# Stage boundaries of a two-layer hybrid decoder worked by token halves

## Chip, core and metric

One core of a Trainium2 chip. The metric is the device time of one execution in microseconds, as the median of the runs; lower is better.

## What is computed

The reference is a two-layer language model step over 520 tokens (512 of a prompt and 8 decode tokens), with 1024 features, all in fp32. Each layer is

```
x = x + 0.5 * rmsnorm(swiglu(rmsnorm(x, g0), wi, wo), g1)   # FFN, d_ff 2816
x = x + rmsnorm(mixer(rmsnorm(x, g2)), g3)                  # layer 0: attention + conv, layer 1: gated recurrence
x = x + 0.5 * rmsnorm(swiglu(rmsnorm(x, g4), wi, wo), g5)   # FFN
x = x + (p @ w_pe) * sigmoid(rmsnorm(x, g6) @ w_pg)         # "PLE"
```

so there are eight stages, numbered s = 0 to 7: FFN, mixer, FFN, PLE, and the same again. Every stage but the PLE ones ends in a product whose output y is normalised over all 1024 features (the statistic called post) before it is added to x. The new x is at once the input of the next stage, whose own normalisation (the statistic called pre) is applied to the products, after the matmul.

## The kernel before

**Layout.** Features lie on the 128 partitions in KC = 8 chunks, and the 520 tokens in the free dimension, in two halves of HALF = 260. A product of one 128-wide output tile over 8 chunks takes three matmuls for each chunk and half: the fp32 operands are each split into a high and a low part (`act_hi`, `act_lo`, `w_hi`, `w_lo`) and hi·hi, lo·hi and hi·lo are summed in PSUM. So a tile over 8 chunks is 48 matmuls of 128x128 by 260 columns. PSUM is used as four accumulators in turn (`acc`, ACCS = 4).

**Weights.** The weights are a stream of units of up to 2048 columns, in two slots. SP loads a unit into `raw` (line 477), ACT rounds it to `w_hi` (L634, in the FFN's loop L776), DVE makes `w_lo` = raw - `w_hi` (L964). A unit goes into the slot of the unit two places before it, so that ACT may write it only when TensorE has done the last tile of that unit (`REFILL`, `done`). The one exception is the unit that is loaded across a stage boundary (`across`): there POOL makes `w_lo`, in two parts of 1024 columns (L532).

**An FFN stage** runs over the hidden tiles in two parts, HID = (12, 10). In each part it makes hidden tiles, one unit of 2048 columns and two tiles (g and u) for each; DVE scales both out of PSUM (L1063), makes the next unit's `w_lo`, multiplies (L1068), ACT rounds to `hid_hi` (L704) and DVE takes the rest, `hid_lo` (L1073). Then come 8 output tiles, each its own unit of 12 or 10 chunks (1536 or 1280 columns), added into y. The order on DVE for a hidden tile is: both drains, the `w_lo` of the unit after next, product, `hid_lo`.

**A stage boundary** (`begin`, at s = 1, 2, 3, 5, 6, 7) is written out by hand on each engine.
- The output tiles 0 to 7 run one after the other over both halves. DVE drains each and adds up the squares that ACT makes; tile 7 is drained and squared by halves (L1081, L733).
- TensorE sums the squares over the features with a matmul by a constant (L1557, L1560), ACT takes the root (L679, L682), DVE the reciprocal by halves (L1025, L1027).
- Then for each of the 8 chunks, over all 520 tokens: DVE scales y (t, L1037), adds it to x (L1041), ACT rounds to `act_hi` (L666) and squares x (L671), DVE makes `act_lo` (L1017), POOL adds the square into `xsum` (L516).
- TensorE follows chunk by chunk with the first three tiles of the next stage at once (`k_outer`, L1513), the product with `act_lo` last in each chunk; before the last chunk it does the pre statistic (L1568). The fourth tile (`tile`, L1475) follows alone. DVE makes the pre reciprocal over 520 tokens (L1051) and drains the four tiles after it.
- In a PLE stage ACT rounds the second input p to `p_hi` (L693) between chunks 4 and 5, POOL makes `p_lo` (L541) after its last square, and the tiles that use them (`pe0` to `pe3`) follow straight behind the fourth tile.

## Time and profile before

| | us |
|---|---|
| median of 3 runs | 2273.6 |
| lowest and highest run | 2269.76, 2273.71 |
| span of the profiled execution | 2269.0 |
| TensorE busy in it | 2155.9 |
| DVE busy | 1142.8 |
| ACT busy | 696.5 |
| POOL busy | 214.6 |

The profiled execution is shown by its span, from its first to its last instruction; the median of the runs is 4.6 us above this span, and the lowest run 0.8 us. Times in rows of the timeline and of the chain count from the start of the span. A duration is that of an instruction from its start to its end, so that where an engine waits inside an instruction for a resource, the wait is in it. A matmul row that says x6 merges six.

### The profile page before, as it was taken

The page shows a single profiled execution, that of the slowest core. Times are in us where ns is not written, and L with a number is a line of the kernel's source. Part 1 is how long each engine was busy: PE and PEld are TensorE (multiplying, and loading weights), DVE is VectorE, ACT ScalarE, POOL GpSimd, SP SyncE. Part 2 cuts the span into 40 slices and gives each one's busy share as a digit, 9 for nine tenths or more (in the row PEclk, how much of TensorE's full clock was granted, in tenths as well). Part 3 has the DMA queues.
Part 4 walks back from the last instruction along what each step waited for, and adds up shares of the span by engine and source line. Part 5 has one row for each costly group of instructions (what it writes and reads, how often), then busy time and mean ns, then how long its engine had stood idle before and what let it go on. Part 6 is the DMA issues. An engine that isn't in the chain of part 4 may idle for free.

```text
span 2269.0 us, 39498 instructions
## 1 busy us (share of the span) xinstructions
PE 2155.9 (95%) x17060; PEld 2094.9 (92%) x17060; DVE 1142.8 (50%) x1271; ACT 696.5 (31%) x834; POOL 214.6 (9%) x170
## 2 busy tenths in 40 slices
PE   8999999799999899999989999999788899999988
PEld 8999999797868899999979999999788799999978
DVE  6433443854554743344476442443897764334365
ACT  4221222322333322122334221222355332222232
POOL 2000000401110200000043000000322200000021
PEclk9999999987979999999999999999999999999999
DMA  4222222231131222322222222222122222222221
GB/s 170 86 86 98 93 72 96 89 118 56 61 117 67 75 93 70 109 87 77 93 75 75 104 78 96 93 79 91 58 71 95 75 88 82 84 99 93 70 97 66
DMA packets 35726, 197.50 MB, mean 87 GB/s; under 512 B 4760, under 2 KB 5048, under 8 KB 19760
## 3 DMA queue, kind: packets, MB, share of 16 engines
q1 hardware_dynamic: 31680, 183.87, 23.4%
q0 software_dynamic: 3952, 12.28, 1.7%
q8 instruction: 70, 1.15, 0.2%
q14 instruction: 24, 0.20, 0.0%
HBM read 191.68 MB, written 4.46 MB: 86 GB/s over the span
## 4 chain that ended last, share of the span: by engine, by line
PE 86%; DVE 10%; ACT 2%; issue 1%; POOL 0%; DMA 0%; POOLq 0%; DVEq 0%; ACTq 0%
PE acc L1475 77%; PE acc L1513 3%; DVE t L1037 2%; DVE x L1041 2%; DVE act_lo L1017 2%; PE acc L1670 1%; PE acc L1744 1%; DVE w_lo L964 1%; PE acc L1628 1%; PE acc L1710 1%; ACT w_hi L634 1%; PE acc L1730 0%; DVE rs_post L1025 0%; POOL xsum L516 0%; DVE rs_post L1027 0%
## 5 line engine op out<-in xcount | busy, mean ns | idle before, releaser
L1475 PE MATMUL acc<-act_hi,w_hi 128*128 128x260 f32 x3464 | 702.2, 284 | 7.5 <-DVE w_lo L964 6.2
L1475 PE MATMUL acc<-act_hi,w_lo 128*128 128x260 f32 x3464 | 700.4, 284 | 0.0
L1475 PE MATMUL acc<-act_lo,w_hi 128*128 128x260 f32 x3464 | 699.6, 284 | 0.0
L1475 PEld LDWEIGHTS acc<-act_hi,w_hi 128*128 128x128 f32 x3464 | 536.4, 189 | 12.4 <-DVE w_lo L964 9.1
L1475 PEld LDWEIGHTS acc<-act_hi,w_lo 128*128 128x128 f32 x3464 | 535.6, 189 | 0.5
L1475 PEld LDWEIGHTS acc<-act_lo,w_hi 128*128 128x128 f32 x3464 | 534.8, 189 | 0.5
L964 DVE TENSOR_TENSOR w_lo<-raw,w_hi 128x2048 fp32r<-128x2048 f32 (+4 forms) x189 | 380.7, 2014 | 190.1 <-ACT w_hi L634 110.0
L634 ACT ACTIVATE w_hi<-raw 128x2048 fp32r<-128x2048 f32 (+3 forms) x131 | 205.8, 1571 | 363.4 <-PE acc L1475 353.1
L1475 PE MATMUL acc<-hid_hi,w_lo 128*128 128x260 f32 x1408 | 283.0, 282 | 0.0
L1475 PE MATMUL acc<-hid_lo,w_hi 128*128 128x260 f32 x1408 | 283.0, 282 | 0.0
L1475 PE MATMUL acc<-hid_hi,w_hi 128*128 128x260 f32 x1408 | 282.8, 282 | 0.0
L1063 DVE TENSOR_TENSOR us<-acc,rs_pre 128x520 f32<-128x520 f32 x88 | 61.5, 699 | 345.2 <-PE acc L1475 345.2
L1475 PEld LDWEIGHTS acc<-hid_lo,w_hi 128*128 128x128 f32 x1408 | 216.8, 188 | 0.0
L1475 PEld LDWEIGHTS acc<-hid_hi,w_hi 128*128 128x128 f32 x1408 | 216.7, 188 | 0.0
L1475 PEld LDWEIGHTS acc<-hid_hi,w_lo 128*128 128x128 f32 x1408 | 216.6, 188 | 0.0
L776 ACT ACTIVATE w_hi<-raw 128x2048 fp32r<-128x2048 f32 x64 | 122.7, 1918 | 226.6 <-PE acc L1475 226.6
L532 POOL TENSOR_TENSOR w_lo<-raw,w_hi 128x1024 fp32r<-128x1024 f32 x12 | 30.5, 2565 | 1601.3 <-ACT w_hi L634 1601.3
L1513 PE MATMUL acc<-act_hi,w_hi 128*128 128x260 f32 x456 | 75.9, 306 | 64.6 <-ACT act_hi L666 63.1
L704 ACT ACTIVATE hid_hi<-us 128x520 f32 (+1 forms) x88 | 56.4, 641 | 248.4 <-DVE us L1068 248.4
L1513 PEld LDWEIGHTS acc<-act_hi,w_hi 128*128 128x128 f32 x456 | 66.5, 207 | 67.8 <-issue 67.2
L701 ACT ACTIVATE gs<-gs 128x520 f32<-128x520 f32 x88 | 56.4, 641 | 155.1 <-DVE gs L1063 155.1
L1073 DVE TENSOR_TENSOR hid_lo<-us,hid_hi 128x520 f32 (+1 forms) x88 | 61.6, 700 | 83.2 <-ACT hid_hi L704 83.2
(232 smaller groups left out, 1824.8 us busy)
## 6 DMA issues: line engine op xcount, KB each, us to landing
raw<-in_weights SPq DMA_DIRECT2D x122, 1024.0 KB, 4.8
raw<-in_weights SPq DMA_DIRECT2D x32, 768.0 KB, 4.2
raw<-in_weights SPq DMA_DIRECT2D x32, 640.0 KB, 3.9
ring<-in_k_pages POOLq DMA_DIRECT2D x16, 256.0 KB, 3.5
ring<-in_v_pages POOLq DMA_DIRECT2D x16, 256.0 KB, 3.4
raw<-in_weights SPq DMA_DIRECT2D x12, 256.0 KB, 6.4
x<-in_x SPq DMA_DIRECT2D x8, 260.0 KB, 7.2
out_y<-x SPq DMA_DIRECT2D x8, 260.0 KB, 2.0
```

Of the source, the lines that this page charges most:

```text
L634: nc.scalar.activation(w_hi[slot][:, 0:size], raw[slot][:, 0:size], ACT.Copy).then_inc(hi_ready, 1)
L701: nc.scalar.activation(gs[e][:, :], gs[e][:, :], ACT.Silu).then_inc(silu_ready, 1)
L704: nc.scalar.activation(hid_hi[:, j, :] if isinstance(j, int) else hid_hi[:, j, :].rearrange("p a n -> p (a n)"), us[e][:, :], ACT.Copy).th ...
L776: nc.scalar.activation(w_hi[slot][:, :], raw[slot][:, :], ACT.Copy).then_inc(hi_ready, 1)
L964: nc.vector.tensor_tensor(w_lo[slot][:, 0:size], raw[slot][:, 0:size], w_hi[slot][:, 0:size].bitcast(F32), ALU.subtract).then_inc(lo_ready, 1)
L1017: nc.vector.scalar_tensor_tensor(out=act_lo[:, c, :], in0=x[:, c, :], scalar=pre_gain(s, c), in1=act_hi[:, c, :].bitcast(F32), op0=ALU.mul ...
L1037: nc.vector.scalar_tensor_tensor(out=t[c % 2][:, :], in0=y[:, c, :], scalar=post_gain(s, c), in1=rs_post[:, :], op0=ALU.mult, op1=ALU.mult)\
L1041: nc.vector.tensor_tensor(x[:, c, :], x[:, c, :], t[c % 2][:, :], ALU.add).then_inc(x_ready, 1)
L1063: nc.vector.tensor_tensor(two(out[:, :]), acc[a][:, :, 0:HALF], two(rs_pre[:, :]), ALU.mult)\
L1073: nc.vector.tensor_tensor(pick(hid_lo), us[e][:, :], pick(hid_hi).bitcast(F32), ALU.subtract)\
L1475: ins = nc.tensor.matmul(a[0:width, half, 0:HALF], w[slot][:, at:at + width], m[:, half * HALF:(half + 1) * HALF], start=first and n == 0, ...
L1513: ins = nc.tensor.matmul(accs[n][:, half, 0:HALF], w[unit % 2][:, at:at + P], part[:, half * HALF:(half + 1) * HALF], start=start, stop=stop)
```

## The change

The plan of jobs and the hand-written boundaries are redone on all engines.
- **Hidden parts.** HID is (14, 8). The output product of the first part is 8 tiles over 14 chunks (`part0` to `part7`, 1792 columns each); that of the second part is 8 tiles over 8 chunks, in four units of two tiles and 2048 columns, as in the mixers.
- **Last four output tiles.** Tiles 0 to 3 run as before. Tiles 4 and 5 run together over the first half of the tokens (job `out45.0`), then 6 and 7 (`out67.0`), then 4 and 5 over the second half (`out45.1`) and 6 and 7 (`out67.1`). The post statistic is two jobs, one for each half; `post0` runs inside `out45.1`, before its sixth chunk.
- **First four input tiles.** They are four jobs of two tiles and one half: `first0.0`, `first1.0` (first half), `first0.1`, `first1.1` (second half). `post1` runs inside `first0.0`, before its seventh chunk, `pre0` inside `first0.1`, before its second, `pre1` inside `first1.1`, before its third.
- **Vector work.** t, the addition to x, `act_hi`, the square, `act_lo` and POOL's addition each run over 260 tokens, first for all chunks of the first half, then for those of the second; the reciprocals of pre are by halves too. The drains of the two-tile jobs take both tiles' halves in one instruction of 520 columns.
- **Weights.** The first unit of the next stage takes the slot of tiles 4 and 5, which is free only when `out45.1` has ended; ACT rounds it and DVE makes its `w_lo` within `begin`. The second unit's two parts are rounded by ACT between chunks and split by POOL between its additions.
- **PLE.** POOL issues the load of p once `out67.1` has ended; ACT makes `p_hi` at the end of `begin`, behind the rounding of the unit that follows `first1.1`.

The core of the diff (the same idea on every engine):

```
-HID = (12, FT - 12)
+HID = (14, FT - 14)
...
+        if s % 4:
+            pl.add_job(f"{s}.post1")
+            pl.add_job(f"{s}.first0.0")
+            pl.add_job(f"{s}.first1.0")
+            pl.add_job(f"{s}.pre0")
+            pl.add_job(f"{s}.first0.1", units[0])
+            pl.add_job(f"{s}.pre1")
+            pl.add_job(f"{s}.first1.1", units[1])
+            return
...
+            pl.add_unit(f"{s}.out{m}", (*what, k0, KC, [col(m, 2)]))
+        for m in range(4):
+            pl.add_job(f"{s}.out{m}", f"{s}.out{m // 2 * 2}")
+        pl.add_job(f"{s}.out45.0")
+        pl.add_job(f"{s}.out67.0")
+        pl.add_job(f"{s + 1}.post0")
+        pl.add_job(f"{s}.out45.1", f"{s}.out4")
+        pl.add_job(f"{s}.out67.1", f"{s}.out6")
...
+            def begin(s):
+                add_half(s, 0, 1)
+                across_split(s, 0)
+                add_half(s, 0, 2)
+                add_half(s, 0, 3)
+                across_split(s, 1)
+                for c in range(4, KC):
+                    add_half(s, 0, c)
+                for c in range(1, KC):
+                    add_half(s, 1, c)
...
+                    if s % 4 == 3:
+                        wait_job(pool, f"{s - 1}.out67.1")
+                        pool.dma_start(p_raw[:, :, :], p_d[s // 4]).then_inc(p_loaded, 16)
+                    begin(s)
...
+            def across_half(s, part):
+                n = across(s)
+                size = PLAN.units[n][2]
+                if part:
+                    wait_job(act, f"{s - 1}.out67.1")
+                else:
+                    act.wait_ge(raw_loaded[n % 2], 16 * (n // 2) + 16)
+                    act.wait_ge(slot_half_free, POSTS.index(s) + 1)
+                at = slice(part * size // 2, (part + 1) * size // 2)
+                nc.scalar.activation(w_hi[n % 2][:, at], raw[n % 2][:, at], ACT.Copy)\
+                    .then_inc(hi_ready if part else across_hi, 1)
+            def begin(s):
+                root(f"{s}.post0", rs_post, 0)
+                done(f"{s - 1}.out45.1")
+                square_pair(s - 1, "out45.1")
+                for c in (0, 1):
+                    high_half(s, 0, c)
+                    square_half(s, 0, c)
+                across_half(s, 0)
+                for c in (2, 3):
+                    high_half(s, 0, c)
+                    square_half(s, 0, c)
+                across_half(s, 1)
+                high_half(s, 0, 4)
+                square_pair(s - 1, "out67.1")
+                for c in (5, 6, 7):
+                    high_half(s, 0, c)
+                for c in (4, 5, 6, 7):
+                    square_half(s, 0, c)
+                root(f"{s}.post1", rs_post, 1)
+                for c in range(KC):
+                    high_half(s, 1, c)
+                    square_half(s, 1, c)
+                    if c == 4:
+                        root(f"{s}.pre0", rs_pre, 0)
+                done(f"{s}.first0.1")
+                root(f"{s}.pre1", rs_pre, 1)
+                done(f"{s}.first1.1")
+                if s % 4 == 3:
+                    act.wait_ge(p_loaded, 16 * (s // 4 + 1))
+                    nc.scalar.activation(p_hi[:, :, :], p_raw[:, :, :], ACT.Copy).then_inc(ph_ready, 1)
             def hidden(s, j, jobs, e, unit_hi):
-                g, u, tile = jobs
-                act.wait_ge(drained[g % ACCS if isinstance(g, int) else g[0]],
-                            g // ACCS + 1 if isinstance(g, int) else g[1])
...
+            def first_drain(s, u, half):
+                name = f"{s}.first{u}.{half}"
+                wait_job(dve, name)
+                src, rs = tile_of(J[name]), both(rs_pre, half)
+                if IS_FFN(s):
+                    ins = nc.vector.tensor_tensor(half_of(gu[u], half), src, rs, ALU.mult)
+                elif s == S_AB:
+                    ins = nc.vector.scalar_tensor_tensor(out=half_of(q[:, 2 * u:2 * u + 2, :], half), in0=src,
+                                                         scalar=HD ** -0.5, in1=rs, op0=ALU.mult, op1=ALU.mult)
+                else:
+                    out = lru_v if s == S_C else sig
+                    ins = nc.vector.tensor_tensor(half_of(out[:, 2 * u:2 * u + 2, :], half), src, rs, ALU.mult)
+                drains(ins, name)
...
+            def begin(s):
+                invert(f"{s}.post0", rs_post, 0)
+                dve.wait_ge(half_made, 1)
+                out_pair(s - 1, "out45.1")
+                scale_half(s, 0, 0)
+                scale_half(s, 0, 1)
+                join_half(s, 0, 0)
+                join_half(s, 0, 1)
+                done(f"{s - 1}.out45.1")
+                low_half(s, 0, 0)
+                add_pair(s - 1, "out45.1")
+                for c in range(2, KC):
+                    scale_half(s, 0, c)
+                    low_half(s, 0, c - 1)
+                    join_half(s, 0, c)
+                    if c == 4:
+                        out_pair(s - 1, "out67.1")
+                    if c == 6:
+                        add_pair(s - 1, "out67.1")
+                low_half(s, 0, KC - 1)
+                invert(f"{s}.post1", rs_post, 1)
+                scale_half(s, 1, 0)
+                for c in range(KC):
+                    join_half(s, 1, c)
+                    if c < KC - 1:
+                        scale_half(s, 1, c + 1)
+                    low_half(s, 1, c)
+                    if c == 4:
+                        invert(f"{s}.pre0", rs_pre, 0)
+                        first_drain(s, 0, 0)
+                    if c == 6:
+                        first_drain(s, 1, 0)
+                invert(f"{s}.pre1", rs_pre, 1)
+                first_drain(s, 0, 1)
+                done(f"{s}.first0.1")
+                first_drain(s, 1, 1)
+                done(f"{s}.first1.1")
...
+            def out_pair(s, pair):
+                name = f"{s}.{pair}"
+                half, at = int(pair[-1]), 6 if pair.startswith("out67") else 4
+                out = half_of(y[:, at:at + 2, :], half)
+                wait_job(dve, name)
+                drains(nc.vector.tensor_tensor(out, tile_of(J[name]), out, ALU.add) if IS_FFN(s) else
+                       nc.vector.tensor_copy(out, tile_of(J[name])), name)
...
+            def add_pair(s, pair):
+                half, e = int(pair[-1]), pair.startswith("out67")
+                dve.wait_ge(ysq_ready, KC * POSTS.index(s + 1) + 5 + e + 2 * half)
+                for i in range(1 if e else 2):
+                    dve.wait_ge(ysum_added, ysum_count(s + 1, 3 + 2 * e + 3 * half + i))
+                    nc.vector.tensor_tensor(cols(ysum, half), cols(ysum, half), cols(ysq[e], i), ALU.add)\
+                        .then_inc(ysum_added, 1)
...
+            def half_pair(name, unit, half, chunks, inp, wait_hi=None, wait_lo=None, before=None, after=None):
+                accs = claim(J[name])
+                for i, c in enumerate(chunks):
+                    if before is not None:
+                        before(i)
+                    hi, lo = inp(c)
+                    hi, lo = cols(hi, half), cols(lo, half)
+                    for k, (w, part, wait) in enumerate(((w_hi, hi, wait_hi), (w_lo, hi, None), (w_hi, lo, wait_lo))):
+                        if wait is not None:
+                            wait(i)
+                        for n in range(2):
+                            at = (2 * c + n) * P
+                            ins = nc.tensor.matmul(accs[:, n, 0:HALF], w[unit % 2][:, at:at + P], part,
+                                                   start=i == 0 and k == 0, stop=i == len(chunks) - 1 and k == 2)
+                    if after is not None and i < len(chunks) - 1:
+                        after(i, ins)
+                ins.then_inc(acc_ready, 1)
+            def last_pairs(s, inp):
+                n = U[f"{s}.out4"]
+                wait_unit(n)
+                half_pair(f"{s}.out45.0", n, 0, range(KC), inp)
+                wait_unit(n + 1)
+                half_pair(f"{s}.out67.0", n + 1, 0, range(KC), inp)
+                half_pair(f"{s}.out45.1", n, 1, range(KC), inp,
+                          before=lambda i: post(s + 1, 0) if i == 5 else None)
+                half_pair(f"{s}.out67.1", n + 1, 1, range(KC), inp,
+                          after=lambda i, ins: ins.then_inc(slot_half_free, 1) if i == 3 else None)
+            def begin(s, names, units):
+                n = U[f"{s}.{units[0]}"]
+                hi = lambda half: lambda c: pe.wait_ge(acth_ready, act_count(s, half, c))
+                lo = lambda half: lambda c: pe.wait_ge(actl_ready, act_count(s, half, c))
+                def across_ready(c):
+                    if c == 0:
+                        pe.wait_ge(across_hi, POSTS.index(s) + 1)
+                        pe.wait_ge(across_lo, POSTS.index(s) + 1)
+                    if c == 4:
+                        wait_unit(n + 1)
+                wait_unit(n)
+                half_pair(f"{s}.first0.0", n, 0, range(KC), act_in, hi(0), lo(0),
+                          before=lambda i: post(s, 1) if i == 6 else None)
+                half_pair(f"{s}.first1.0", n + 1, 0, range(KC), act_in, before=across_ready)
+                half_pair(f"{s}.first0.1", n, 1, range(KC), act_in, hi(1), lo(1),
+                          before=lambda i: pre_half(s, 0) if i == 1 else None)
+                half_pair(f"{s}.first1.1", n + 1, 1, range(KC), act_in,
```

## Rows read from the trace of the kernel before

**Rows 1.** The page: TensorE's busy time, and the chain that ended last.
```profile
PE 2155.9 (95%) x17060; PEld 2094.9 (92%) x17060; DVE 1142.8 (50%) x1271; ACT 696.5 (31%) x834; POOL 214.6 (9%) x170
...
PE 86%; DVE 10%; ACT 2%; issue 1%; POOL 0%; DMA 0%; POOLq 0%; DVEq 0%; ACTq 0%
```

**Rows 2.** Busy time by stretch: an FFN's loops, then three of six boundaries.
```profile
core 0: us, PE busy (x) PEld busy (x) DVE busy (x) ACT busy (x) POOL busy (x), PEclk, DMA share, GB/s
...
32.00:395.00 363.00, 363.00 (x3027) 363.00 (x3027) 148.89 (x147) 96.97 (x91) 0.00 (x0) 1.00 0.26 90
...
394.94:430.50 35.56, 23.44 (x157) 21.38 (x157) 32.11 (x29) 14.23 (x22) 18.27 (x13) 0.86 0.13 40
730.74:766.50 35.76, 23.30 (x158) 21.02 (x158) 32.43 (x29) 14.37 (x23) 16.62 (x9) 0.86 0.08 30
1129.37:1165.50 36.13, 23.07 (x156) 21.02 (x155) 31.00 (x29) 16.32 (x24) 19.51 (x11) 0.86 0.15 54
```

**Rows 3.** What TensorE waited for, over the span: total, times, longest.
```profile
PE acc L1513 <- ACT act_hi L666: 63.1, 7, 9.2
PE acc L1513 <- DVE act_lo L1017: 16.4, 25, 0.7
```

**Rows 4.** Timeline of the boundary at s = 1: start, us, what.
```profile
391.13 2.29 DVE L964 TENSOR_TENSOR w_lo<-raw,w_hi 128x2048 fp32r<-128x2048 f32 x1 [1.11 <-ACT w_hi L634]
...
395.09 0.76 DVE L1081 TENSOR_TENSOR y<-acc,y 128x260 f32<-128x260 f32 x2 [1.67 <-PE acc L1475]
395.61 0.73 ACT L733 ACTIVATE ysq<-y 128x260 f32<-128x260 f32 x2 [3.00 <-DVE y L1081]
...
396.83 0.48 ACT L679 ACTIVATE rs_post<-acc,eps 128x260 f32<-128x260 f32 x1 [0.48 <-PE acc L1560]
...
397.34 1.78 DVE L1025 RECIPROCAL rs_post<-rs_post 128x260 f32<-128x260 f32 x1 [1.49 <-ACT rs_post L679]
...
399.04 1.72 DVE L1027 RECIPROCAL rs_post<-rs_post 128x260 f32<-128x260 f32 x1
399.62 5.09 POOL L532 TENSOR_TENSOR w_lo<-raw,w_hi 128x1024 fp32r<-128x1024 f32 x2 [377.19 <-ACT w_hi L634]
...
405.31 0.73 ACT L666 ACTIVATE act_hi<-x,params 128x520 fp32r<-128x520 f32 x1 [5.76 <-DVE x L1041]
...
406.29 1.64 PE L1513 MATMUL acc<-act_hi,w_hi 128*128 128x260 f32 x6 [9.06 <-ACT act_hi L666]
...
410.32 0.92 PE L1513 MATMUL acc<-act_hi,w_hi 128*128 128x260 f32 x6
```

**Rows 5.** The same boundary: DVE and POOL over the chunks, and the pre statistic.
```profile
406.60 0.75 DVE L1017 SCALAR_TENSOR_TENSOR act_lo<-x,params,act_hi 128x520 fp32r<-128x520 f32 x1
...
407.27 0.75 DVE L1037 SCALAR_TENSOR_TENSOR t<-y,half_norm,rs_post 128x520 f32<-128x520 f32 x1
...
408.05 1.86 POOL L516 TENSOR_TENSOR xsum<-xsum,xsq 128x520 f32<-128x520 f32 x1 [3.34 <-ACT xsq L671]
408.05 0.70 DVE L1041 TENSOR_TENSOR x<-x,t 128x520 f32<-128x520 f32 x1
408.67 1.80 DVE L1017 SCALAR_TENSOR_TENSOR act_lo<-x,params,act_hi 128x520 fp32r<-128x520 f32 x1
...
414.30 1.30 POOL L516 TENSOR_TENSOR xsum<-xsum,xsq 128x520 f32<-128x520 f32 x1 [2.66 <-ACT xsq L671]
414.31 1.85 DVE L1041 TENSOR_TENSOR x<-x,t 128x520 f32<-128x520 f32 x1
...
424.42 3.54 DVE L1017 SCALAR_TENSOR_TENSOR act_lo<-x,params,act_hi 128x520 fp32r<-128x520 f32 x2
...
427.45 1.14 PE L1568 MATMUL acc<-xsum,mean_of 128*128 128x260 f32 x4 [0.17 <-POOL xsum L516]
```

**Rows 6.** DVE and ACT behind the last hidden tile of stage 0.
```profile
337.65 0.70 DVE L1063 TENSOR_TENSOR us<-acc,rs_pre 128x520 f32<-128x520 f32 x1 [5.07 <-PE acc L1475]
339.02 1.49 DVE L964 TENSOR_TENSOR w_lo<-raw,w_hi 128x1280 fp32r<-128x1280 f32 x1 [0.67 <-ACT w_hi L634]
...
341.89 0.70 DVE L1073 TENSOR_TENSOR hid_lo<-us,hid_hi 128x520 fp32r<-128x520 f32 x1 [0.78 <-ACT hid_hi L704]
...
337.70 1.28 ACT L634 ACTIVATE w_hi<-raw 128x1280 fp32r<-128x1280 f32 x1 [4.45 <-PE acc L1475]
```

**Rows 7.** The PLE boundary at s = 3, and the chain behind its fourth tile.
```profile
1150.49 1.06 ACT L693 ACTIVATE p_hi<-p_raw 128x1040 fp32r<-128x1040 f32 x1
...
1162.38 2.40 POOL L541 TENSOR_TENSOR p_lo<-p_raw,p_hi 128x1040 fp32r<-128x1040 f32 x1
...
1165.77 5.72 PE acc L1475 x48
1171.49 0.62 issue
...
1173.82 1.90 ACT w_hi L634
```

More of the change, by code:

```diff
@@ L372, in two, with half_of, both @@
             return ap.rearrange("p (a n) -> p a n", a=2)
+        def half_of(ap, half):
+            return ap[:, :, half * HALF:(half + 1) * HALF]
+        def both(ap, half):
+            return cols(ap, half).unsqueeze(1).broadcast_to([P, 2, HALF])
         def acc_of(name):
@@ L736, in ffn, with out_squares @@
+            def out_squares(s):
+                for m in range(4):
+                    squares(s, m)
+                if POSTS.index(s + 1):
+                    act.wait_ge(table_set, POSTS.index(s + 1))
+                nc.scalar.activation(table_use[:, :], eps[:, :], ACT.Sqrt).then_inc(table_set, 1)
+                square_pair(s, "out45.0")
+                square_pair(s, "out67.0")
             def ffn(s):
@@ L778, in attention @@
             def attention(s):
-                for m in range(4):
-                    done(f"{s}.q{m}")
                 act.wait_ge(f_z, 1)
@@ L854, in attention @@
                     nc.scalar.activation(act_hi[:, c, :], q[:, c, :], ACT.Copy).then_inc(mixh_ready, 1)
-                for m in range(KC):
-                    squares(s, m, m % 2, f"{s}.out{m}")
-                    done(f"{s}.out{m}")
+                out_squares(s)
             def recurrent(s):
@@ new lines, in outputs @@
+            def outputs(s):
+                for m in range(4):
+                    name = f"{s}.out{m}"
+                    wait_job(dve, name)
+                    out = two(y[:, m, :])
+                    drains(nc.vector.tensor_tensor(out, tile_of(J[name]), out, ALU.add) if IS_FFN(s) else
+                           nc.vector.tensor_copy(out, tile_of(J[name])), name)
+                    if m:
+                        add_square(s, m)
+                    done(name)
+                for pair in ("out45.0", "out67.0"):
+                    out_pair(s, pair)
+                    add_pair(s, pair)
```

413 lines of the change are left out of this document (200 added, 213 removed).

## The prediction

> **What bounds the kernel now.** I read the page first: TensorE is busy 95% of the span and has 86% of the chain that ended last [rows 1]. An FFN's loops leave it no gap: 363.0 us busy of 363.0, 0.12 us for a matmul [rows 2]. So only its gaps can be won, and each of the six boundaries has one: of 35.6 to 36.1 us between the last output tile and the fourth input tile, 12 to 13 are idle, and the mean granted clock is 0.86 in the three that are shown, and the other three are like them [rows 2]. By the waits, 63.1 us of the idle time stand before the first `act_hi`, the longest 9.2, and 16.4 before the `act_lo` of single chunks [rows 3]. Those are the two targets of the change.
>
> The engine columns of the same stretches matter more: DVE is busy 32.1 of 35.6 us [rows 2]. The timeline shows with what. A 520-column operation takes 0.70 to 0.75 us and the next starts 0.62 to 0.67 after it [rows 5]. But where POOL is adding, one takes 1.80: `act_lo` starts at 408.67, while POOL's addition runs to 409.91, and ends at 410.47. At 414.31 the addition to x waits in the same way, and at 408.05 it is POOL's that is longer, 1.86 for 1.30, behind a DVE operation started with it [rows 5]. So these two-input operations of DVE and POOL's run one at a time, and the two make one queue. (The Trainium skill, "GPSIMD Engine Reference", § 1 Specifications, says that POOL shares its SBUF interfaces with VectorE, with contention for DVE instructions with two SBUF inputs; by that, splitting work into halves frees nothing, and the rows agree.) From the end of the last output tile at 394.94 the queue ends with the last `act_lo` at 427.96, 33.0 us later [rows 5]; the eight chunks take 3.1 us each, where TensorE needs 2.16 for three tiles. The boundary is bound by this queue, not by the latency at its head.
>
> **The change, part by part.** I count from E, the end of the last output tile (now of `out67.1`).
>
> *TensorE's own work* is unchanged in number: 192 matmuls for the last four tiles and 192 for the first four, 23 us each at 0.12.
>
> *What is won.* `out67.0` ends 96 matmuls and `post0` before E: 11.5 + 0.9 = 12.4. `post0`, before the sixth chunk, ends at E-7.7; root 0.48 and a half reciprocal 1.70 [rows 4] follow: DVE can begin scaling at E-5.4. Before, the half reciprocals ended 5.8 after the last tile (400.76 [rows 4]). That is 11 us earlier, and `act_hi` 0 will stand ready at E. The first wait of 9.1 goes.
>
> *What the queue now holds.* Half operations do not appear from SBUF in the trace. Two drains of 260 columns took 0.76 together, 0.44 of it the first [rows 4], so 0.32 apart; from 520 columns (0.62 and 0.67), less 260 at the 1.04 ns a column between the 520 and the 2048-column operation (0.70, 2.29), come 0.35 and 0.40. I take these, 1.15 for a half chunk's three; lower bound 1.0, upper 1.3 (the full latency). (The Trainium skill, "VectorE: DVE Perf Modes", § The TRN2 errata, has a fixed cost of an instruction, and (N+151)/0.96 ns for an fp32 tensor_tensor; it speaks against halves. The 520-column row agrees, 699 against 0.70. By it the 24 added operations would cost 3.8 us a boundary where my spacings give 2.9.) POOL: 1.30 for 520 and 2.40 for 1040 columns [rows 5, 7], so 0.75 for 260.
> 1. From E-5.4 to E-1.0: drain of `out45.1` 0.7, four half operations 1.5, and the `w_lo` of the first unit, 2.2. Before, that `w_lo` (2.29 at 391.13 [rows 4]) lay in DVE's idle time ahead of the boundary; its slot is now free only when `out45.1` ends. It is ready 1 us before TensorE needs it, so it costs only the queue.
> 2. To E+3.3: POOL's first addition 0.75, the first part of the second unit's `w_lo` 2.5 (5.09 for two [rows 4]), two additions of post squares 0.7, `act_lo` 0.
> 3. Six rounds of the first half. Within a round `act_lo` waits for `act_hi`, which is not started until x is: 0.43 for x, 0.51 for ACT's half (0.73 less 260 columns at 0.83 ns; 1.28 against 1.90 for 1280 and 2048 columns [rows 4, 6, 7]) and 0.06 between, against 0.35 and 0.4 of DVE's own work, so 0.25 idle, 1.4 a round, 8.4. Two POOL additions between, 1.6; the second part of `w_lo` 2.5; a post addition 0.35; the last `act_lo` 0.3. To E+16.4.
> 4. `post1`'s root stands on ACT behind squares 4 to 7, which go at the pace of POOL's additions (0.75 each, three of them): DVE idle 2.3; reciprocal 1.75, scaling 0.5. To E+21.0.
> 5. Eight rounds of the second half: 11.2, five POOL additions in their way 3.9, the reciprocal of `pre0` 1.75 and two drains 1.4, which before came after the last `act_lo`. To E+39.2.
>
> So the last `act_lo` comes 39.2 after E instead of 33.0. The 11 us won at the head are spent on work moved into the queue (`w_lo` 2.2, drains and additions 2.4, `pre0` with two drains 3.2), on 24 more instructions (2.9), POOL's halves (1.4), and the idle of rounds and root (about 5).
>
> 6. Behind it TensorE has `first1.1`: 48 matmuls 5.8, `pre1` 0.5, so E+45.6; in most boundaries the next unit's `w_lo` is later: `pre1` at E+41.4 (square 0.4, addition 0.75, statistic 0.6 [rows 4, 5]), root, reciprocal, drain and `w_lo` 0.5 + 1.75 + 0.7 + 2.3, so E+46.7. Before, the fourth tile ended at 35.6 + 5.7 = 41.3 [rows 2, 7]. **+5.4** at s = 2, 5, 6. At s = 1 the next unit is that of the 8-wide tile f, its split is short, and it is `first1.1` that counts: **+4.3**.
>
> *PLE, s = 3 and 7.* Before, `p_hi` (1.06) is made between chunks 4 and 5 and `p_lo` (2.40) is done at 1164.8, 6.7 us before the fourth tile ends; the tiles on p follow 0.6 later [rows 7]. Now ACT first rounds the unit freed by `first1.1`, 1.90 after its end [rows 7], then p; DVE's `w_lo` of that unit, 2.29, is ahead of POOL's `p_lo` in the queue: 1.9 + 2.3 + 2.4 = 6.6 after `first1.1`, at E+51.9 against E+42.8. **+9.1** each. Nothing lies between on TensorE, so nothing hides it.
>
> *FFN's second part, four times.* The last `hid_lo` came 4.95 us after the last hidden tile (337.64 to 342.59), and the tenth chunk of the output tile needs it at 9 x 0.72 = 6.5 [rows 6]: hidden. With 8 chunks it is needed at 5.0, and ACT's and DVE's split ahead of it grow from 1280 to 2048 columns: 1.28 to 1.90 and 1.49 to 2.29. It comes at 6.4. **+1.4** each. DVE, SP's loads and the first part (14 chunks, more slack) stay hidden: 149 us DVE in 363 [rows 2].
>
> **Sum.** 3 x 5.4 + 4.3 + 2 x 9.1 + 4 x 1.4 = 44.3 us, on the span of 2269.0: 2313. The median of the runs stands 4.6 above that span, so **2318**.
>
> Bounds for one boundary: with half operations at 1.0 and POOL's at 0.65, 16 x 0.15 + 12 x 0.1 = 3.6 less, so +1.8; at 1.3 and 0.85, 3.6 more. Over six boundaries that is 22 us either way: 2296 to 2340.
>
> **The rivals.**
> - **The halves interleave freely** (faster). The additions of POOL fall into DVE's reciprocals, drains and waits for ACT, and those waits are filled. This takes up to 3.9 + 1.6 of additions, 3.5 of rounds, 2.3 of the root: 11 us of each boundary. Six times 11 against 44 give -22: 2252. It decides from 7.4 us a boundary on. For it speaks that DVE has free time of its own between 394.94 and 400; against it, that both additions in the rows ran beside a waiting DVE or waited for it [rows 5]. 12%.
> - **Only the waits vanish** (slower, less). ACT keeps up (5 us a boundary): 44 - 30 = 14, 2288. What speaks for it is that I know no half-round from the trace; the costs at PLE and FFN stay, as they hang on nothing of this. 18%.
> - **The clock falls more.** In the second half TensorE works 0.72 us in rounds of 2.2, less dense than now. After the idle 9 us the first six matmuls took 1.64 where later ones take 0.92 [rows 4], and the mean is 0.86 of 2.4 GHz, so part ran at 1.2. If all of `first1.1` ran at the lower level, 5.8 us more a boundary and 35 in all: 2352; at 2 us each, 2330. Slower by over 2340: 8%.
> - **The forecast**, 2300 to 2340: 58%. About no change, between these: 4%.
>
> That the change does not do what it says can be left out: the order of each engine is written out by hand.
>
> **How the numbers follow.** The likeliest case gives 2318. The range reaches to the middle rival's low side and the clock's: 2282 to 2338. A measurement of this kernel tells about 0.2%, 4.5 us. Faster by more: 12% and a little of the neighbours, 0.13. Within: 0.05. Slower: 0.82.
>
> **What the profile would show.** Right: no wait of 9 us before the first `act_hi`; instead gaps of some 1.4 us per chunk before `act_lo` or `act_hi` in both `first0` jobs; DVE busy through the boundary; 46 us from the last output tile to the end of the first four; one gap of 5 us or more before `pe0`; one of 1.4 in the eighth chunk of each FFN's `out0`. Wrong: half rounds under 1.5 us, POOL's additions beside reciprocals only, `w_lo` of the next unit ready before `first1.1` ends.

## The result and the profile after

The changed kernel takes 2321.28 us (median of 4 runs, 2319.32 to 2321.76), against 2272.1 for the kernel before: a ratio of 1.0221, interval 1.0204 to 1.0238. It is slower by 49 us; 2318 was forecast. The span of its profiled execution is 2320.1, 51.1 more than before, where the forecast added 44.3.

The page after, its first part and the chain by engine, beside [rows 1]:

```profile
PE 2194.0 (95%) x17060; PEld 2125.3 (92%) x17060; DVE 1148.1 (49%) x1417; ACT 712.8 (31%) x920; POOL 208.8 (9%) x212
...
PE 80%; DVE 12%; ACT 4%; issue 2%; POOL 1%; DMA 0%; POOLq 0%; SPq 0%; DVEq 0%; ACTq 0%
```

TensorE has as many matmuls as before, and 38 us more in which it is busy. That is no added work: a matmul takes longer at the lower clock (0.22 us instead of 0.12 in this trace). DVE has 146 more instructions. TensorE's share of the chain fell from 86 to 80%.

What TensorE waited for, over the whole span, beside [rows 3]:

```profile
PE acc L1748 <- ACT act_hi L749: 47.9, 48, 3.4
PE acc L1748 <- DVE act_lo L1164: 16.6, 10, 2.4
PE acc L1647 <- POOL p_lo L596: 13.3, 2, 6.6
PE acc L1685 <- ACT act_hi L724: 10.0, 1, 10.0
...
PE acc L1647 <- DVE hid_lo L1244: 5.7, 4, 1.4
```

The six waits of 9 us are gone, as the change meant. The one large wait in the fourth row, 10.0 us, is at the start of the program. In their place stand 48 waits for single half chunks of `act_hi`, eight in each boundary, and ten for `act_lo`: 64.5 us in the boundaries, where before there were 54.5 for `act_hi` (63.1 less 8.6 at the start) and 16.4. The two waits for `p_lo` (6.6 each) and the four for `hid_lo` (1.4 each) are new.

The boundaries by stretch, from E, the end of `out67.1`, to the first matmul behind the first four tiles, for s = 1, 2 and 3, and the first matmuls of the PLE's `pe0`. The granted clock, as a share of 2.4 GHz, is the column before the last two. From the same event to the same event the kernel before took 41.4, 41.5 and 42.9 us ([rows 2] end before the fourth tile). At s = 1 the fifth input tile starts at 445.46 already, so this boundary is 45.2.

```profile
core 0: us, PE busy (x) PEld busy (x) DVE busy (x) ACT busy (x) POOL busy (x), PEclk, DMA share, GB/s
400.28:445.62 45.34, 34.93 (x204) 31.63 (x203) 33.75 (x54) 14.79 (x34) 17.47 (x23) 0.77 0.15 48
739.17:785.17 46.00, 33.78 (x203) 30.27 (x201) 35.93 (x55) 17.45 (x35) 14.15 (x15) 0.81 0.13 46
1145.37:1197.13 51.76, 34.12 (x202) 30.54 (x200) 38.16 (x55) 21.96 (x41) 19.20 (x18) 0.78 0.21 67
...
1197.13:1200.50 3.37, 3.37 (x15) 3.37 (x16) 0.36 (x1) 0.00 (x0) 0.00 (x0) 0.50 0.18 74
```

Two rounds of the first half at s = 1 and the start of a third show the queue. A round is what DVE does for one half chunk: `act_lo`, the addition to x of the next one, the scaling of the one after it. Times are starts:

```profile
404.87 0.49 DVE L1164 SCALAR_TENSOR_TENSOR act_lo<-x,params,act_hi 128x260 fp32r<-128x260 f32 x1 [0.18 <-ACT act_hi L749]
...
405.23 0.75 POOL L554 TENSOR_TENSOR xsum<-xsum,xsq 128x260 f32<-128x260 f32 x1 [2.83 <-ACT xsq L756]
...
405.28 0.99 DVE L1158 TENSOR_TENSOR x<-x,t 128x260 f32<-128x260 f32 x1
...
406.85 0.49 DVE L1164 SCALAR_TENSOR_TENSOR act_lo<-x,params,act_hi 128x260 fp32r<-128x260 f32 x1 [0.18 <-ACT act_hi L749]
...
406.87 0.80 PE L1748 MATMUL acc<-act_hi,w_hi 128*128 128x260 f32 x2 [0.94 <-ACT act_hi L749]
...
408.14 2.35 POOL L566 TENSOR_TENSOR w_lo<-raw,w_hi 128x1024 fp32r<-128x1024 f32 x1 [0.20 <-ACT w_hi L769]
408.15 0.69 DVE L1253 TENSOR_TENSOR y<-acc,y 128x520 f32<-128x520 f32 x1
...
408.76 2.03 DVE L1151 SCALAR_TENSOR_TENSOR t<-y,half_norm,rs_post 128x260 f32<-128x260 f32 x1
```

POOL's addition takes 0.75 us and DVE's addition to x, started 0.05 after it, 0.99 instead of 0.42. The round from `act_lo` to `act_lo` is 1.98 (404.87 to 406.85), while TensorE needs 0.72 for its six matmuls at the upper clock. When POOL splits 1024 columns, scaling a half chunk takes 2.03 instead of 0.48. A drain from PSUM that started with POOL's instruction took its usual 0.69. Not every round is held up: over the six boundaries, 38 of 96 additions to x took over 0.6 us. And a round that no addition of POOL holds up still takes 1.41 (`act_lo` at 421.17 and 422.58), with 0.18 in which DVE waits for ACT's `act_hi`.

The half reciprocal of `post1`, and the later end of the same boundary:

```profile
417.83 1.78 DVE L1146 RECIPROCAL rs_post<-rs_post 128x260 f32<-128x260 f32 x1 [2.34 <-ACT rs_post L744]
...
436.56 0.49 DVE L1164 SCALAR_TENSOR_TENSOR act_lo<-x,params,act_hi 128x260 fp32r<-128x260 f32 x1 [0.58 <-ACT act_hi L749]
...
440.64 0.69 PE L1720 MATMUL acc<-xsum,mean_of 128*128 128x260 f32 x2
...
441.88 1.78 DVE L1146 RECIPROCAL rs_pre<-rs_pre 128x260 f32<-128x260 f32 x1 [4.84 <-ACT rs_pre L744]
```

The last `act_lo` ends at 437.05, 36.8 us after the last output tile; it was 33.0 [rows 5]. The statistic `pre1` was done 4.3 after it, where 2.2 was forecast, since the matmuls up to there ran at the lower clock (0.43 for two, 0.24 once the clock was up again at 441). DVE is busy 33.8 us of the boundary's 45.3 (32.1 of 35.6 before the fourth tile in the kernel before [rows 2]): it waits 2.34 for the root of `post1`, 4.84 for that of `pre1`, and 3.0 for `act_hi` in twelve rounds.

### The profile page after: what moved, and what is told of

Read it like the earlier page. It is cut to its first block, busy times and chain, and to the rows that moved or that the text cites. A ratio compares the mean times of both kernels' runs of the same rounds, so it can differ in the third digit from the quotient of the medians.

```text
span 2320.1 us, 39701 instructions
## 1 busy us (share of the span) xinstructions
PE 2194.0 (95%) x17060; PEld 2125.3 (92%) x17060; DVE 1148.1 (49%) x1417; ACT 712.8 (31%) x920; POOL 208.8 (9%) x212
## 4 chain that ended last, share of the span: by engine, by line
PE 80%; DVE 12%; ACT 4%; issue 2%; POOL 1%; DMA 0%; POOLq 0%; SPq 0%; DVEq 0%; ACTq 0%
PE acc L1647 68%; PE acc L1748 5%; PE acc L1685 3%; DVE x L1158 3%; ACT act_hi L749 2%; DVE act_lo L1164 2%; DVE w_lo L1075 1%; PE acc L1903 1%; PE acc L1977 1%; DVE t L1151 1%; DVE rs_post L1146 1%; ACT w_hi L689 1%; PE acc L1943 1%; DVE rs_pre L1146 1%; DVE ysum L1269 1%
## 5 line engine op out<-in xcount | busy, mean ns | idle before, releaser
L1647 PE MATMUL acc<-act_lo,w_hi 128*128 128x260 f32 x3272 | 660.1, 283 | 0.0
L1075 DVE TENSOR_TENSOR w_lo<-raw,w_hi 128x2048 fp32r<-128x2048 f32 (+3 forms) x173 | 376.7, 2177 | 178.8 <-ACT w_hi L689 98.9
L1231 DVE TENSOR_TENSOR gu<-acc,rs_pre 128x520 f32<-128x520 f32 x168 | 116.7, 697 | 353.8 <-PE acc L1647 353.8
L1647 PE MATMUL acc<-hid_hi,w_hi 128*128 128x260 f32 x1152 | 232.4, 283 | 5.7 <-DVE hid_lo L1244 5.7
L1647 PE MATMUL acc<-hid_hi,w_lo 128*128 128x260 f32 x1152 | 232.0, 283 | 0.0
L1647 PE MATMUL acc<-hid_lo,w_hi 128*128 128x260 f32 x1152 | 231.3, 282 | 0.0
L1647 PEld LDWEIGHTS acc<-hid_hi,w_hi 128*128 128x128 f32 x1152 | 177.4, 188 | 6.6 <-DVE hid_lo L1244 6.6
L1647 PEld LDWEIGHTS acc<-hid_hi,w_lo 128*128 128x128 f32 x1152 | 177.3, 188 | 0.0
L1748 PE MATMUL acc<-act_hi,w_hi 128*128 128x260 f32 x480 | 121.1, 338 | 49.8 <-ACT act_hi L749 47.9
L554 POOL TENSOR_TENSOR xsum<-xsum,xsq 128x260 f32<-128x260 f32 x84 | 63.9, 761 | 983.2 <-ACT xsq L756 980.6
L814 ACT ACTIVATE hid_hi<-gu 128x520 f32 (+1 forms) x88 | 56.2, 639 | 253.5 <-DVE gu L1239 253.5
L1748 PE MATMUL acc<-act_lo,w_hi 128*128 128x260 f32 x480 | 110.4, 315 | 16.6 <-DVE act_lo L1164 16.6
```

The source lines that it names most:

```text
L554: nc.gpsimd.tensor_tensor(cols(xsum, half), cols(xsum, half), cols(xsq[c % 2], half), ALU.add)\
L814: nc.scalar.activation(hid_hi[:, j, :] if isinstance(j, int) else hid_hi[:, j, :].rearrange("p a n -> p (a n)"), us[e], ACT.Copy).then_inc ...
L1075: nc.vector.tensor_tensor(w_lo[slot][:, 0:size], raw[slot][:, 0:size], w_hi[slot][:, 0:size].bitcast(F32), ALU.subtract).then_inc(lo_ready, 1)
L1231: nc.vector.tensor_tensor(two(out), acc[a][:, :, 0:HALF], two(rs_pre[:, :]), ALU.mult)\
L1647: ins = nc.tensor.matmul(a[0:width, half, 0:HALF], w[slot][:, at:at + width], m[:, half * HALF:(half + 1) * HALF], start=first and n == 0, ...
L1748: ins = nc.tensor.matmul(accs[:, n, 0:HALF], w[unit % 2][:, at:at + P], part, start=i == 0 and k == 0, stop=i == len(chunks) - 1 and k == 2)
```

## The experiments

The theory under test: DVE and POOL form one queue across a boundary, and its length sets the time; beside it stand two separate costs, `p_lo` and `hid_lo`. The rival: the latency at the head of a boundary, or the round trip to ACT (from the addition to x over `act_hi` to `act_lo`), sets it. Ratios are to the kernel before, run on the same chip.

| kernel | us | ratio, interval |
|---|---|---|
| changed | 2321.28 | 1.0221, 1.0204 to 1.0238 |
| p_early | 2299.41 | 1.0122, 1.0101 to 1.0142 |
| hid_first | 2314.40 | 1.0201, 1.0173 to 1.0230 |
| root_early | 2313.44 | 1.0197, 1.0168 to 1.0226 |
| three | 2287.80 | 1.0077, 1.0059 to 1.0095 |
| add2_after | 2290.16 | 1.0081, 1.0061 to 1.0101 |
| three_add2 | 2266.45 | 0.9977, 0.9965 to 0.9989 |
| add2_before | 2239.97 | 0.9870, 0.9853 to 0.9886 |
| part_late | 2270.18 | 0.9997, 0.9984 to 1.0010 |
| pe_stat | 2249.71 | 0.9913, 0.9896 to 0.9931 |
| pe_stat_late | 2247.01 | 0.9895, 0.9879 to 0.9912 |
| pe_stat_both | 2250.03 | 0.9914, 0.9894 to 0.9934 |

**p_early.** On ACT, in the second half's loop:

```
                     if c == 4:
                         root(f"{s}.pre0", rs_pre, 0)
+                        if s % 4 == 3:
+                            act.wait_ge(p_loaded, 16 * (s // 4 + 1))
+                            nc.scalar.activation(p_hi[:, :, :], p_raw[:, :, :], ACT.Copy).then_inc(ph_ready, 1)
...
-                if s % 4 == 3:
-                    act.wait_ge(p_loaded, 16 * (s // 4 + 1))
-                    nc.scalar.activation(p_hi[:, :, :], p_raw[:, :, :], ACT.Copy).then_inc(ph_ready, 1)
```

> The changed kernel with one edit: ACT rounds p to p_hi in the second half of the PLE boundaries, right behind the root of pre0, instead of behind the unit that first1.1 frees. Theory (TensorE waits for p_lo, 6.6 us in each PLE boundary, and then runs at the lower clock for some 3 us): both waits go, the rounding (1.06) hides behind DVE's reciprocal of pre0 (1.78), and the time falls by 2 x (6.6 + 1.4) = 16 us, to 2305. Rival (another wait stands right behind this one, such as the w_lo of the next unit or the gates' scaling): TensorE stops at the same place for another reason and less than 6 us come off.

22 us less. The chain of this kernel from inside `first1.1` on, at s = 3:

```profile
1182.46 4.29 PE acc L1748 x36
1186.75 0.01 issue
1186.76 13.30 PE acc L1647 x109
```

TensorE goes over without a gap, and nothing else stood behind the wait. More came off than the 16 expected. From the end of the last output tile (1142.9 here) to `pe0` it is now 43.9 against 51.8, and from `pe0` to the next stage's loop 60.9 (1186.76 to 1247.70) against 63.2 (1197.13 to 1260.31): 10.2 at s = 3. At s = 7 it is 45.1 against 51.7, and 38.8 against 40.9 from there to the end: 8.8. Of each, 6.6 is the wait itself and 2.2 lies behind `pe0`, where the granted clock is 1.00 in the first 3.4 us, against 0.50; the other 1.3 at s = 3 lie ahead of the end of `first1.1`. The last 2.4 us between the two traces are the start of the program (the FFN loop began at 34.59 in that of the changed kernel, here at 32.20).

**hid_first.** On DVE, and likewise on ACT:

```
-                unit_lo()
+                late = isinstance(j, int) and tile % FT == FT - 1
+                if not late:
+                    unit_lo()
...
                     .then_inc(hidl_ready, 1)
+                if late:
+                    unit_lo()
```

> The changed kernel with one edit: at the last hidden tile of each FFN, ACT and DVE finish hid_hi and hid_lo before they split the next unit. Theory (the split, grown from 1280 to 2048 columns, stands in front of hid_lo, which is needed after 7 chunks now instead of 9): the four waits of 1.4 us in the eighth chunk go, 5.6 us less, 2316. Rival (the second output unit is now late in turn): the same loss in another place, no change.

7 us less by the medians; the intervals overlap, so the time alone does not carry it. The trace does: the four waits for `hid_lo` are gone from TensorE's list, no other took their place, and the FFN stages 0, 2 and 6 are each 1.7 us shorter. In the changed kernel `hid_lo` was complete 6.4 us after the last hidden tile:

```profile
351.73 0.70 DVE L1231 TENSOR_TENSOR gu<-acc,rs_pre 128x520 f32<-128x520 f32 x1 [4.53 <-PE acc L1647]
353.74 2.29 DVE L1075 TENSOR_TENSOR w_lo<-raw,w_hi 128x2048 fp32r<-128x2048 f32 x1 [1.31 <-ACT w_hi L689]
...
357.41 0.70 DVE L1244 TENSOR_TENSOR hid_lo<-gu,hid_hi 128x520 fp32r<-128x520 f32 x1 [0.77 <-ACT hid_hi L814]
```

In this kernel it starts 2.3 us after the tile's drain begins, and the split follows behind it:

```profile
350.92 0.70 DVE L1235 TENSOR_TENSOR gu<-acc,rs_pre 128x520 f32<-128x520 f32 x1 [4.53 <-PE acc L1655]
...
353.21 0.70 DVE L1250 TENSOR_TENSOR hid_lo<-gu,hid_hi 128x520 fp32r<-128x520 f32 x1 [0.78 <-ACT hid_hi L816]
354.94 2.29 DVE L1079 TENSOR_TENSOR w_lo<-raw,w_hi 128x2048 fp32r<-128x2048 f32 x1 [1.04 <-ACT w_hi L689]
```

**root_early.** On ACT:

```
+                root(f"{s}.post1", rs_post, 1)
                 for c in (4, 5, 6, 7):
                     square_half(s, 0, c)
-                root(f"{s}.post1", rs_post, 1)
```

> The changed kernel with one edit: ACT takes the root of post1 before the squares 4 to 7 of the first half, not behind them. Theory (the boundary is one queue of DVE and POOL, and DVE's 2.3 us without work at this place lengthen it one for one): the root comes 1.8 us earlier, up to 0.8 of it goes back to POOL additions that now fall between DVE's operations, 1.0 to 1.8 less in each of six boundaries, 6 to 11 us in all, 2310 to 2315. Rival (TensorE, not DVE, is late at the start of the second half, since first1.0 runs until then): no change.

8 us less by the medians, again with overlapping intervals. TensorE's waits for `act_hi` fell from 47.9 in 48 to 42.9 in 42. In the traces the six boundaries are 5.1 us shorter in sum, but unevenly: 2.1 and 1.4 at s = 1 and 5, 0.2 to 0.7 in the other four, where 1.0 to 1.8 was expected in each. So the direction is shown, and the size only in part.

**three**, those three edits together.

> The changed kernel with the three earlier edits together: p_hi in the second half, hid_lo ahead of the last split, the root of post1 ahead of the squares. Theory (separate costs, each in its own place): the gains of 22, 7 and 8 us add up, 2284; what is left above the kernel before, some 12 us, is the queue of DVE and POOL in the boundaries, some 2 us in each. Rival (the halves are sound, and these three slips were all that was wrong with them): 2271 or less.

33.5 us of the expected 37 came off, and 17 us above the kernel before remain, clear of noise. So the slips were two thirds of the loss. The rest is not the slips': at s = 1 this kernel still has 43.5 us from the last output tile to the fifth input tile (396.18 to 439.69), against 41.4, and the six boundaries together are 12 us longer than before. Which part of that is the halves, and which the work moved behind E (`w_lo` of the first unit, 2.28; `pre0`'s reciprocal and the drains), no run takes apart.

**add2_after and add2_before.** The price of POOL's additions in either kernel, by leaving all but 2 columns of each out:

```
-                nc.gpsimd.tensor_tensor(cols(xsum, half), cols(xsum, half), cols(xsq[c % 2], half), ALU.add)\
-                    .then_inc(xsum_added, 1)
+                nc.gpsimd.tensor_tensor(cols(xsum, half)[:, 0:2], cols(xsum, half)[:, 0:2],
+                                        cols(xsq[c % 2], half)[:, 0:2], ALU.add).then_inc(xsum_added, 1)
```

> The changed kernel with one edit: POOL's additions of squares cover 2 columns of a half in place of 260; the sum of squares behind the pre statistic of the split boundaries is left out but for these columns. Waits and the number of instructions stay. Theory (DVE's operations and POOL's run one at a time): an addition of 0.75 us becomes one of about 0.2, seven of them stand in DVE's way and some pace the root, so 4 to 6 us less in each of six boundaries, 24 to 36 in all, 2285 to 2297. Rival (the rounds are paced by the round trip to ACT): at most 1 us a boundary, over 2315.

> The kernel before with one edit: in the six boundaries after a post statistic POOL's additions of squares cover 2 columns in place of 520; the rest of the sum behind their pre statistic is left out. Theory (DVE and POOL are one queue there too): six additions of about 1.1 us less stand in DVE's way, 6.6 us, but TensorE cannot take the first three tiles in under 8 x 2.16 plus 2 at the lower clock and 1 for the statistic behind the first act_hi, so 3 to 4.5 us a boundary, 18 to 27 in all: 2246 to 2255. Rival (the additions ran in time that DVE did not need): under 5 us in all.

Both are 31 us faster than their own kernel. So DVE waited for POOL in both, and the rival of hidden additions falls in both. The kernel before gained more than the 18 to 27 expected. By the traces its six boundaries are 26.7 us shorter, 4.5 each, which is the upper bound that I had set. Almost all of the other 4.5 of 31.2 lie in the mixer stages 1 and 5, which the edit does not touch. Stage 1 alone, from its fifth input tile to its last output tile, takes 286 to 297 us in the thirteen traces with the same matmuls, and the granted clock in it varies (294.2 at 0.85 in the kernel before, 286.4 at 0.88 in pe_stat_late). The chain at s = 1 shows what bounds the boundary now: TensorE's matmuls follow one another once they start.

```profile
403.02 2.73 DVE x L1042
406.75 17.59 PE acc L1514 x126
```

From the first of them, at 406.75, to the end of the first three tiles it is 20.6 us; I had allowed 20.3 for all 144, the statistic and the clock. That bound was right.

**three_add2.** Are the halves better once POOL is out of the way?

> The kernel with the three edits, and POOL's additions cut to 2 columns of a half in the six boundaries (the rest of the sum behind their pre statistic is left out), to be set against the kernel before with the same cut, 2240. Theory (POOL is only one part; DVE's 24 more instructions, the unit's w_lo, the drains and the round trips to ACT within the boundary stay): about 28 us less than 2288, so 2256 to 2262, and still 16 to 22 above 2240. Rival (working by halves wins once POOL is out of DVE's way, as the next stage's first tiles can start at once): 2240 or less.

21 us less than the three edits alone, where 28 was expected (2256 to 2262), and 26 us above the kernel before with the same cut, where 16 to 22 was expected. The rival falls: even with POOL's additions all but gone, the changed order is the slower one here. TensorE still has 27 waits for `act_hi` (19.9 us) and 12 for `act_lo` (20.3), while in the kernel before with that cut only the wait at the head of each boundary is left. The round trip to ACT is part of it: at s = 1 DVE waits 3.0 us for `act_hi`, in twelve rounds, and never in the kernel before with the cut; its busy time there is 30.4 against 29.1. The traces of the two are 29.7 us apart. Of these 16.7 lie in the boundaries, 5.4 are `post0`, which now runs ahead of them (below), and 4.6 more lie in stage 1, which varies.

**part_late.** The kernel before, on POOL:

```
+                        if part:
+                            pool.wait_ge(x_ready, x_count(s, 0))
                         at = slice(part * size // 2, (part + 1) * size // 2)
```

> The kernel before with one edit: POOL makes the second part of the across unit's w_lo only after DVE has finished the addition to x of chunk 0. Theory (one queue, whose length counts and not its order): the first act_hi comes 2 us earlier, TensorE's longest wait shrinks from 9.1 to about 7, but the 2.5 us of POOL then stand before later chunks; the time stays within 1 us a boundary, 2266 to 2279. Rival (the latency at the head of the boundary is what counts, as a change that starts the next stage earlier supposes): 2 us less in each of six, 2260.

This is the sharpest test between queue and latency at the head. The head became shorter and the time stayed (0.9984 to 1.0010). TensorE's list of waits:

```profile
PE acc L1515 <- ACT act_hi L668: 51.0, 7, 8.6
PE acc L1515 <- DVE act_lo L1019: 25.3, 38, 0.8
```

12 us have gone from the waits at the head [rows 3], and 9 have come back behind `act_lo`, in 13 more waits. In its trace the six boundaries even take 3 us more in sum, and stage 1 takes 3 less, as it varies anyway. So an earlier start of this stage, whose queue is full, was worth nothing.

**pe_stat.** So the queue itself has to get shorter. ACT writes the squares in the rounded type and TensorE adds them up; POOL's 7 additions of each boundary are gone and nothing is left out:

```
+                    pe.wait_ge(xsq_ready, KC * s + c + 1)
+                    for half in range(2):
+                        ins = nc.tensor.matmul(a[:, half, 0:HALF], mean_r[:, :], cols(square_of(c), half),
+                                               start=c == 0, stop=c == KC - 1)
```

> The kernel before with POOL's additions taken out for good: ACT writes the squares in the rounded type, and TensorE sums them over chunks and features by 16 matmuls of 260 columns with the constant, accumulated in PSUM, between the products of the chunks. All results are computed. Theory (one queue of DVE and POOL, freed of 9 us; TensorE then sets the pace with 18 matmuls for the tiles and 2 for the square a chunk, 2.4 us, where DVE needs 2.05): 3.3 us less in each of six boundaries, 20 in all, 2253. Rival (the additions cost nothing where they were, and TensorE's 16 matmuls come on top): 6 us more.

It beats the kernel before by 21.6 us (0.9896 to 0.9931), 3.3 below the theory's number. By the traces 15.4 of the 20.9 us lie in the boundaries, 2.6 in each where 3.3 was expected, and 4.5 in stage 1, which varies. So the mechanism is shown, and the closeness of the total is in part luck. No `act_lo` is left in TensorE's list of waits, and DVE's rounds at s = 1 are 2.08 us for a whole chunk (`act_lo` at 409.54 and 411.62).

**pe_stat_late and pe_stat_both**, with the POOL parts of part_late and with both parts late.

> The last kernel and the later second part of the across unit together. Theory: with POOL's additions gone the queue has 0.35 us a chunk to spare, so the 2 us won at the head are kept now, where the edit alone moves nothing: 5.3 us less in each boundary, 32 in all, 2241, that is some 12 below the kernel without the later part. Rival (DVE is still the bound and takes the 2.5 us later): no difference between the two.

> The kernel before with the pre statistic on TensorE, and both parts of POOL's w_lo made late: the first behind the addition to x of chunk 0, the second behind that of chunk 1. Theory: scaling chunk 0 is no longer held up (1.63 for 0.75), the first act_hi comes 0.9 us earlier than with the second part late alone, and TensorE, which sets the pace now, keeps it: 5 us less than that kernel's 2247, about 2242. Rival (the first part is then late for TensorE's second group of products, which needs it 1 to 2 us after the first act_hi): no gain.

Neither is clear of pe_stat: 2247 and 2250, with intervals that overlap. In the trace the head did get shorter with one part late: TensorE waited 51.6 for `act_hi` in all, against 64.0 in pe_stat, its `act_lo` waits did not come back (1.7 in all), and the span was 2239.3 against 2248.1, 7.2 of it in the boundaries. But the median of its timed runs is 2247.01, so the 12 us expected are not shown; whether 3 or 9 are won stays open. With both parts late the expected 5 us did not come. That is the rival's number, but not for its reason: at s = 1 TensorE waits for nothing ahead of its second group of products. 5.4 us more went from the waits for `act_hi` (46.2 in all), and 8.1 came back behind `act_lo` (9.8 in 14). POOL's second part holds up DVE's scaling, `act_lo` of chunk 1 stands behind it, and TensorE waits for that.

```profile
406.40 2.82 POOL L539 TENSOR_TENSOR w_lo<-raw,w_hi 128x1024 fp32r<-128x1024 f32 x1 [0.63 <-DVE x L1055]
...
406.92 2.87 DVE L1051 SCALAR_TENSOR_TENSOR t<-y,half_norm,rs_post 128x520 f32<-128x520 f32 x1
...
411.25 0.99 PE L1528 MATMUL acc<-act_lo,w_hi 128*128 128x260 f32 x6 [1.06 <-DVE act_lo L1031]
```

## Why the prediction was right, point by point

**The bound.** Shown in the main. POOL's additions and DVE's operations are on the path in both kernels: cutting the additions gains 31 us in either, taking them out for good gains 21.6 in the kernel before, and moving work within the queue gains nothing (part_late). The head's wait was won and given back as 58 small ones. But in the changed kernel it is not this queue alone: DVE is idle 11 us of a boundary of 45, for ACT's `act_hi` in each round and for the two roots. The forecast had these waits in its rounds and in its fourth and sixth step. Only the root of `post1` has a run of its own (root_early).

**The terms, in the trace after.**

| term | forecast | measured |
|---|---|---|
| last `act_lo` after E, s = 1 | 39.2 | 36.8 |
| boundary at s = 1 | +4.3 | 45.2 - 41.4 = +3.8 |
| at s = 2 | +5.4 | 46.0 - 41.5 = +4.5 |
| at s = 5 | +5.4 | 46.2 - 42.8 = +3.4 |
| PLE, s = 3, E to `pe0` | 51.9 | 51.8 |
| wait for `hid_lo` | 1.4, four times | 1.4, four times |
| DVE idle before `post1`'s reciprocal | 2.3 | 2.34 |
| a round with an addition of POOL | 1.4 + 0.78 | 1.97 |
| a round without one | 1.4 | 1.41 |
| POOL's 260-column addition | 0.75 | 0.75 |

The half operations were sized well: 0.42 for the addition, 0.48 for the scaling, 0.35 and 0.40 apart. A round with an addition of POOL came out 0.2 shorter, as only 0.56 of its 0.75 came on top of the 1.41. So the queue was over-sized, by 2.4 us at s = 1. Behind it the error went the other way: TensorE came to its last matmuls at the lower clock (0.66 in the mean from 425.9 to 441.0), and `pre1` came 2.1 us later than forecast behind the last `act_lo`. The two nearly cancelled, which is luck. At s = 5 the forecast took the boundary of the kernel before for 41.3, like that at s = 1; it was 42.8.

**The sum, by stretches of the two traces.** A boundary runs from the last output tile to the fifth input tile (in PLE to `pe0`), a stage from there to its last output tile.

| stretch | forecast | measured |
|---|---|---|
| start, up to the first FFN's loop | 0 | 32.2 to 34.6: +2.4 |
| six boundaries | +38.7 | 253.1 to 286.9: +33.9 |
| FFN stages 0, 2, 6 | +4.2 | 1076.9 to 1086.1: +9.2 |
| stages 3 and 4, from `pe0` on | +1.4 | 424.3 to 428.9: +4.6 |
| mixers, stages 1 and 5 | 0 | 442.8 to 442.7: -0.1 |
| stage 7, from `pe0` on | 0 | 39.7 to 40.9: +1.3 |
| sum | +44.3 | +51.1 |

**What the sum left out.** It had nothing for four things.
- `post0` runs before E, within `out45.1`, and lengthens the stage in front by 0.9; in the kernel before the post statistic lies inside the 41.4. I subtracted like from unlike: 0.9 in each of six boundaries, 5.4 us. The FFN stages show it: from the start of the loop to the last output tile s = 0 took 362.7 before and 365.7 after (34.59 to 400.28), 0.9 for `post0` and 1.4 for the `hid_lo` wait.
- The other 0.7 or 0.8 in each FFN stage, about 3 us in all, I cannot place.
- After the 6.6 us wait in PLE the clock is down: 0.50 in the 3.4 us from 1197.13. That leaves 1.5 us more at s = 3 and 1.3 at s = 7 than in the kernel before.
- The start of the program took 2.4 us longer in this trace. It is not shown to be the edit's: the loop begins between 32.2 and 34.6 us in the thirteen traces of this case (at 33.8 in part_late, a variant of the kernel before), and in some traces of either kernel the first 44 matmuls take 7.0 to 7.1 us instead of 5.5.

These are some 13.6 us. Against them the boundaries took 4.8 us less than forecast, and the mixers 1.9 less than with their `post0`. So the span came out 6.8 us above the forecast one, 2313.3. In the median only 3.3 of it is seen (2321.3 against 2318), because the forecast added the 4.6 us by which the median of the kernel before stood above its profiled span; here it stood 1.2 above. That is luck too. Small slips of the working weigh less: its second step reaches E+3.3 only with 0.35 for the `act_lo` that it puts at 0, the PLE's 51.9 starts from 45.3 and not from the 45.6 of the sixth step, and the 24 added instructions cost 2.7 by its own spacings, not 2.9.

**The rivals.** "The halves interleave freely" fell: POOL held up 38 of DVE's 96 additions to x, and cutting them gained 31 us. "Only the waits vanish" fell too, though the wait for ACT was smaller than I took it, 0.18 instead of 0.25. The clock's rival was half right: not 5.8 us a boundary, but about 2 (an estimate, from the 2.1 by which `pre1` came late at s = 1), which the shorter rounds paid for. I counted it as a case of its own where it belonged, in its mild form, into the sum. Of what the profile would show, the gaps of TensorE were fewer than said: 10 waits in 16 half chunks at s = 1.

## What to carry to other kernels

Before starting a stage earlier, add up what its own queue holds: here an engine was busy 32 of 36 us, and a gap on another engine was not a latency to be hidden. Two engines that hold each other up count as one; the way out was to give work of one of them to the engine that waits (TensorE summed the squares with 16 matmuls, 21.6 us gained), not to cut it finer. And where an edit moves a boundary between stages, compare from the same event to the same event, with what now lies outside it.

## What the runs showed of the hardware

- POOL's two-input operations and DVE's with two SBUF inputs held each other up: DVE's 260-column addition to x took 0.99 instead of 0.42 beside POOL's of 0.75, and a 2-column addition on POOL took 195 ns alone and 756 beside DVE's 520-column operations, which take 0.70 to 0.75 us. DVE's drains from PSUM were not held (0.69 beside POOL's 2.35), nor its reciprocals (1.78 beside POOL's additions, at 417.83).

```profile
L517 POOL TENSOR_TENSOR xsum<-xsum,xsq x7: 195/756/758, 408.5 to 421.0; 128x2 f32<-128x2 f32 x7
```

- TensorE's granted clock in the boundary at s = 1 of the changed kernel, by stretches: at the upper level, 2.4 GHz, up to 406.8; then, after waits of 2.4, 0.4 and 0.9 us, at the lower, 1.2 GHz, up to about 416.6, through rounds with shorter waits and then dense work; upper again through dense work (0.98 from 416.6 to 425.9); and after waits of 0.5, 0.9 and 3.1 us lower from 432.6 to 441. In the kernel before, the clock was lower for the first 4 us behind the wait of 9.1 us (0.50 from 406.3 to 410.3) and stayed at 1.00 from there to 427.5, with waits of 0.6 to 0.7 us once in 3.1 us. Over the whole boundary that makes 0.77 against 0.88.
